# Retention: row tiles for the sample frames, and an earlier split of a quarter of the next head's weights

### What does this kernel compute?

```python
u = jnp.einsum('bcjhd,jh,bcjhv->cbhdv', kc, k_decay, vc)
chunk_decay = jnp.exp(cl * log_g)[None, :, None, None]

def step(s, u_c):
    return chunk_decay * s + u_c, s

s_final, s_prev = lax.scan(step, s0, u)
inter = jnp.einsum('bcihd,ih,cbhdv->bcihv', qc, q_decay, s_prev)
return (intra + inter).reshape(b, t, nh, dv), s_final
```

### What does the change do?

The queries of the sample tile stand in tiles of 32 columns that hold two samples' places, so each of the eight matmuls with the old states writes one quarter of the output's rows. The masked copy of v holds four sets instead of eight, and the update takes the upper 64 rows and the lower 64 rows in one matmul each. The first quarter of the next head's weights is rounded in the sixth step of a head and subtracted in the seventh; odd heads hold it in a second buffer. In a head's first step the work of the two steps before now stands after the second slice, as in the other steps.

```diff
--- before.py
+++ after.py
@@ -53,6 +53,7 @@
 HEAD_W = 2 * P + 6
 BY_DVE, BY_ACT = (0, 1, 2), (3, 4, 5, 6)
 RING = 4
+EARLY = 5
 ON_PE, LAST_ORDER = (1, 3, 5, 7), (0, 2, 1, 4, 3, 6, 5, 7, 8)
 STEPS = RH * T
 ATT_SPLITS, ATT_GROUPS = 6, T + 3
@@ -79,7 +80,7 @@
     blk = (i[None, :] // NS) == (i[:, None] // NS)
     parts = {
         "ident": np.eye(P),
-        "rows_b": (i[:, None] // NS) == np.arange(NB)[None, :],
+        "rows_q": (i[:, None] // NS) % 4 == np.arange(4)[None, :],
         "same": blk,
         "other": np.where(blk, 0, NEG),
         "rep16": (i[:, None] < NS) & ((i[None, :] % NS) == i[:, None]),
@@ -274,13 +275,21 @@
         v_rows = [a[:, 2 * P:3 * P] for a in qkv]
         gate, k_dec, scoreT, o_rows, o_norm = ([take(P) for _ in range(2)] for _ in range(5))
         state = [take(P) for _ in range(2)]
-        q_zero, v_zero, s_old = (take(NB * P, "p (b c) -> p b c", b=NB) for _ in range(3))
+        s_old = take(NB * P, "p (b c) -> p b c", b=NB)
+        q_zero, v_four = take(NB * 32, "p (b c) -> p b c", b=NB), take(4 * P, "p (m c) -> p m c", m=4)
         stats, mv, inv_sd = [take(6) for _ in range(2)], [take(2) for _ in range(2)], [take(2) for _ in range(2)]
 
         head_c, head_g = [take(HEAD_W) for _ in range(2)], [take(P) for _ in range(2)]
         kdec, qdec, cdec = ([a[:, 2 * P + 2 * n:2 * P + 2 * n + 2] for a in head_c] for n in range(3))
         reached = [take(n // 4).bitcast(mybir.dt.uint8) for n in SCORES]
+        early_hi, early_lo = (take_rounded(2 * 512, "p (k n) -> p k n", k=2) for _ in range(2))
         back_to(mark)
+
+        def head_hi(h, k):
+            return early_hi[:, k, :] if h % 2 and k < 2 else w_hi[:, k, :]
+
+        def head_lo(h, k):
+            return early_lo[:, k, :] if h % 2 and k < 2 else w_lo[:, k, :]
 
 
 
@@ -853,8 +862,7 @@
             pool.wait_ge(idx_out, 32)
             pool.wait_ge(bias_out, 16)
             pool.memset(q_zero, 0.0).then_inc(pool_set, 1)
-            pool.memset(v_zero, 0.0).then_inc(pool_set, 1)
-            pool.wait_ge(pool_set, 4)
+            pool.wait_ge(pool_set, 3)
             pool.wait_ge(consts_late_in, 16)
             for n in range(STEPS + 1):
                 h, t, b = n // T, n % T, n % 2
@@ -876,8 +884,8 @@
                         if h:
                             pool.wait_ge(u_ps, n - TP)
                         pool.wait_ge(proj_copied, n + 1)
-                        pool.tensor_tensor(v_zero, v_rows[b].unsqueeze(1).broadcast_to([P, NB, P]),
-                                           C("rows_b").unsqueeze(2).broadcast_to([P, NB, P]), ALU.mult).then_inc(vzero_done, 1)
+                        pool.tensor_tensor(v_four, v_rows[b].unsqueeze(1).broadcast_to([P, 4, P]),
+                                           C("rows_q").unsqueeze(2).broadcast_to([P, 4, P]), ALU.mult).then_inc(vzero_done, 1)
                 if n >= 1:
 
                     pool.wait_ge(var_done, n)
@@ -1035,7 +1043,8 @@
             def high_weights(h, chunks=range(4)):
                 act.wait_ge(w_raw_in, 64 * h + 64)
                 for c in chunks:
-                    nc.scalar.copy(w_hi[:, 2 * c:2 * c + 2, :], w_raw[:, 2 * c:2 * c + 2, :]).then_inc(w_hi_done, 1)
+                    to = early_hi if h % 2 and c == 0 else w_hi[:, 2 * c:2 * c + 2, :]
+                    nc.scalar.copy(to, w_raw[:, 2 * c:2 * c + 2, :]).then_inc(w_hi_done, 1)
 
             for u, (j, h) in enumerate(passes):
                 act.wait_ge(idx_done, u + 1)
@@ -1121,7 +1130,7 @@
                     if step:
                         act.wait_ge(proj_done, step)
                     if 0 < step < STEPS:
-                        high_weights(step // T)
+                        high_weights(step // T, range(1, 4))
                     elif step:
                         high_rows(0, w4_first)
                         high_queries(0, w4_first)
@@ -1139,6 +1148,8 @@
                     nc.scalar.copy(qkT[(step - 1) % 2], bank(6, 0, 2 * P)).then_inc(qkT_done, 1)
                 if searches:
                     signs(BY_ACT[2:]).then_inc(signs_done, 1)
+                if step % T == EARLY and step < STEPS - T:
+                    high_weights(step // T + 1, (0,))
                 if step > STEPS:
                     if step == STEPS + 1:
                         act.wait_ge(proj_rot, STEPS)
@@ -1449,8 +1460,9 @@
             def low_weights(h, chunks=range(4)):
                 for c in chunks:
                     v.wait_ge(w_hi_done, 4 * h + c + 1)
-                    nc.vector.tensor_tensor(w_lo[:, 2 * c:2 * c + 2, :], w_raw[:, 2 * c:2 * c + 2, :],
-                                            w_hi[:, 2 * c:2 * c + 2, :].bitcast(F32), ALU.subtract).then_inc(w_lo_done, 1)
+                    early = h % 2 and c == 0
+                    hi, lo = (early_hi, early_lo) if early else (w_hi[:, 2 * c:2 * c + 2, :], w_lo[:, 2 * c:2 * c + 2, :])
+                    nc.vector.tensor_tensor(lo, w_raw[:, 2 * c:2 * c + 2, :], hi.bitcast(F32), ALU.subtract).then_inc(w_lo_done, 1)
 
             v.wait_ge(consts_late_in, 16)
             for u, (j, h) in enumerate(passes):
@@ -1547,9 +1559,9 @@
                     if t == TP:
 
                         v.wait_ge(qkT_done, n + 1)
-                        v.wait_ge(pool_set, 4)
-                        nc.vector.tensor_copy(bass.AP(q_zero.tensor, 0, [[NB * P, P], [P + NS, NB], [1, NS]]),
-                                              qkT[b][:, 0:P].rearrange("p (b c) -> p b c", b=NB)).then_inc(qzero_done, 1)
+                        v.wait_ge(pool_set, 3)
+                        nc.vector.tensor_copy(bass.AP(q_zero.tensor, 0, [[NB * 32, P], [64, NB // 2], [32 + NS, 2], [1, NS]]),
+                                              qkT[b][:, 0:P].rearrange("p (j m c) -> p j m c", j=NB // 2, m=2)).then_inc(qzero_done, 1)
                 if 1 <= step <= STEPS:
 
                     n = step - 1
@@ -1564,7 +1576,9 @@
                     nc.vector.tensor_tensor(qk_s[b].rearrange("p (m h c) -> p m h c", m=2, h=2), swapped, sines,
                                             ALU.mult).then_inc(proj_rot, 1)
                 if step % T == 0 and 0 < step < STEPS:
-                    low_weights(step // T)
+                    low_weights(step // T, range(1, 4))
+                if step % T == EARLY + 1 and step < STEPS - T:
+                    low_weights(step // T + 1, (0,))
                 if step == STEPS:
                     low_rows(0, w4_first)
                 if step == STEPS + 1:
@@ -2140,8 +2154,10 @@
                     pe.wait_ge(state_done, TP * h + TP)
                     pe.wait_ge(qzero_done, h + 1)
                     pe.wait_ge(s_old_in, 16 * h + 16)
-                    for c in range(NB):
-                        last = nc.tensor.matmul(bank(1, 0, P), q_zero[:, c, :], s_old[:, c, :], start=False, stop=c == NB - 1)
+                    for m in range(2):
+                        for j in range(NB // 2):
+                            last = nc.tensor.matmul(bank(1, 0, P)[32 * j:32 * j + 32, :], q_zero[:, 2 * j + m, :], s_old[:, 2 * j + m, :],
+                                                    start=False, stop=m == 1)
                 last.then_inc(o_ps, 1)
                 if t == 0 and h:
                     pe.wait_ge(s_new_done, h)
@@ -2150,8 +2166,10 @@
                     nc.tensor.matmul(bank(2, 0, P), k_dec[b], v_rows[b], start=True, stop=True).then_inc(u_ps, 1)
                 else:
                     pe.wait_ge(vzero_done, h + 1)
-                    nc.tensor.matmul(bank(2), k_dec[b], v_zero[:, 0:4, :], start=True, stop=True)
-                    nc.tensor.matmul(bank(3), k_dec[b], v_zero[:, 4:8, :], start=True, stop=True).then_inc(u_ps, 1)
+                    for r in range(2):
+                        own = slice(64 * r, 64 * r + 64)
+                        last = nc.tensor.matmul(bank(2 + r), k_dec[b][own, :], v_four[own], start=True, stop=True)
+                    last.then_inc(u_ps, 1)
 
             def turn_out(n):
                 pe.wait_ge(on_done, n + 1)
@@ -2204,7 +2222,7 @@
                     if 2 <= step <= STEPS + 1:
                         outputs(step - 2)
 
-                if t == 0 or step >= STEPS:
+                if step >= STEPS:
                     earlier()
                 if 2 <= step < STEPS:
                     pe.wait_ge(silu_done, step - 1)
@@ -2212,10 +2230,11 @@
                     if t == 0 and k % 2 == 0:
                         pe.wait_ge(w_hi_done, 4 * h + k // 2 + 1)
                         pe.wait_ge(w_lo_done, 4 * h + k // 2 + 1)
-                    nc.tensor.matmul(bank(4 + b), hT_hi[:, k, rows], w_hi[:, k, :], start=k == 0, stop=False)
-                    nc.tensor.matmul(bank(4 + b), hT_hi[:, k, rows], w_lo[:, k, :], start=False, stop=False)
-                    last = nc.tensor.matmul(bank(4 + b), hT_lo[:, k, rows], w_hi[:, k, :], start=False, stop=k == KD - 1)
-                    if k == 1 and t:
```

(5 more changed lines are left out.)

### Where does the old version spend its time?

One profiled execution on the slowest core, in us unless ns is written; L12 is line 12 of the kernel. 1 busy time (PEld: TensorE's weight loads), 2 busy tenths in 40 slices (PEclk: granted clock), 3 DMA queues, 4 the chain that ended last, 5 costly groups with the idle time before them and its releaser, 6 DMA issues.

```text
span 1260.7 us, 18112 instructions
## 1 busy us (share of the span) xinstructions
PE 1142.6 (91%) x6481; PEld 945.7 (75%) x6481; DVE 857.2 (68%) x1763; ACT 693.4 (55%) x1191; POOL 237.4 (19%) x276
## 2 busy tenths in 40 slices
PE   5997889999999999999999779997699999999955
PEld 4984577887878897888988557886578888888832
DVE  6539868787878676534232543365899999999935
ACT  6347578686868333243433432212478888888822
POOL 1320033324342200000000000000223333333111
PEclk9999899999999899999999899999699999999978
DMA  8352030404030233422423715013599999999757
GB/s 276 45 118 26 29 97 1 109 2 109 1 86 2 57 99 91 109 78 75 126 67 86 240 52 213 34 50 118 226 372 389 399 392 391 393 390 396 293 199 280
DMA packets 129536, 205.35 MB, mean 163 GB/s; under 512 B 17396, under 2 KB 102804, under 8 KB 117156
## 3 DMA queue, kind: packets, MB, share of 16 engines
q1 hardware_dynamic: 114852, 177.61, 40.7%
q0 software_dynamic: 12864, 21.02, 5.3%
q10 hardware_dynamic: 1728, 5.51, 1.1%
HBM read 182.03 MB, written 34.37 MB: 172 GB/s over the span
## 4 chain that ended last, share of the span: by engine, by line
PE 77%; DVE 11%; DMA 4%; ACT 3%; issue 3%; SPq 1%; POOL 0%; DVEq 0%; POOLq 0%; ACTq 0%
PE psum L2215 5%; PE psum L2217 5%; PE psum L2216 5%; PE psum L2490 4%; PE psum L2488 4%; PE psum L2489 4%; DVE place L1465 3%; PE psum L2363 3%; PE psum L2365 3%; PE psum L2188 3%; PE psum L2364 3%; PE psum L2190 2%; PE psum L2189 2%; PE psum L2507 2%; PE psum L2509 2%
## 5 line engine op out<-in xcount | busy, mean ns | idle before, releaser
L1883 DVE TENSOR_TENSOR place<-place,place 128x2048 fp32r<-128x2048 f32 x64 | 146.2, 2286 | 8.6 <-ACT place L1257 8.6
L1082 ACT ACTIVATE place<-place,place 128x768 uint8<-128x768 f32 (+3 forms) x128 | 125.5, 983 | 6.8 <-DVE place L1496 6.8
L2215 PE MATMUL psum<-place,place 128*128 128x512 f32 x288 | 123.0, 427 | 3.0 <-DVE place L1452 2.9
L1257 ACT CAST place<-place 128x2048 fp32r<-128x2048 f32 x64 | 122.1, 1911 | 0.0
L2217 PE MATMUL psum<-place,place 128*128 128x512 f32 x288 | 114.0, 396 | 0.0
L2216 PE MATMUL psum<-place,place 128*128 128x512 f32 x288 | 113.5, 394 | 0.0
L2488 PE MATMUL psum<-place,place 128*128 128x512 f32 x256 | 106.8, 417 | 0.0
L2490 PE MATMUL psum<-place,place 128*128 128x512 f32 x256 | 101.8, 398 | 0.0
L2489 PE MATMUL psum<-place,place 128*128 128x512 f32 x256 | 100.8, 394 | 0.0
L2188 PE MATMUL psum<-place,place 128*128 128x256 f32 x288 | 87.8, 305 | 3.4 <-ACT place L1104 3.4
L893 POOL TENSOR_TENSOR place<-place,place 128x1 f32<-128x1 f32 x9 | 5.1, 566 | 428.7 <-DVE place L1843 428.7
(11 more groups left out here) (332 smaller groups left out, 3120.5 us busy)
## 6 DMA issues: line engine op xcount, KB each, us to landing
place<-in_w_gate SPq DMA_DIRECT2D x32, 1024.0 KB, 7.7
place<-in_w_up SPq DMA_DIRECT2D x32, 1024.0 KB, 10.0
place<-in_w_down SPq DMA_DIRECT2D x32, 1024.0 KB, 11.0
place<-in_w_in SPq DMA_DIRECT2D x28, 512.0 KB, 6.5
place<-expert_out SPq DMA_DIRECT2D x9, 1024.0 KB, 13.2
place<-in_cache_attn_k SPq DMA_DIRECT2D x32, 256.0 KB, 3.3
place<-in_cache_attn_v SPq DMA_DIRECT2D x32, 256.0 KB, 3.4
place<-in_x_prompt SPq DMA_DIRECT2D x3, 1536.0 KB, 6.9
```

The costliest lines, as they stand in the source:

```text
L1082: last = nc.scalar.activation(reached[j], score[j], ACT.Sign, bias=pivot.bitcast(F32)[:, j:j + 1], scale=-1.0, accum_out=minus[:, j - BY_A ...
L1257: nc.scalar.copy(w_gu_hi[e % 2][:, :, ks, :], w_gu[e % 3][:, :, ks, :]).then_inc(w_hi_done, 1)
L1883: nc.vector.tensor_tensor(w_gu_lo[e % 3][:, :, ks, :], w_gu[e % 3][:, :, ks, :], w_gu_hi[e % 2][:, :, ks, :].bitcast(F32), ALU.subtract).t ...
L2215: nc.tensor.matmul(bank(4 + b), hT_hi[:, k, rows], w_hi[:, k, :], start=k == 0, stop=False)
```

### How long did it take before?

| | |
|---|---|
| median of 3 runs | 1264.91 us (1263.85 to 1265.64) |
| span of the profiled execution | 1260.7 us |
| TensorE (PE) busy in the span | 1142.6 us (91%) |
| VectorE (DVE) | 857.2 us (68%) |
| ScalarE (ACT) | 693.4 us (55%) |
| GpSimd (POOL) | 237.4 us (19%) |
| the chain that ended last | PE 77%, DVE 11%, DMA 4%, ACT 3% |

### What did the forecast say?

TensorE was taken to bound the retention stage. Borders 5.0, quarters 4.8 and halves 3.4 less 1.2 us for the subtraction gave 12.0 us saved: likeliest 1253.0 us, range 1248.5 to 1260.0.

### What happened to the run time?

Faster: a run takes 1.1% less time than it did.

The changed kernel takes 1251.13 us, the median of 4 runs (1248.73 to 1253.72), against 1265.28 us of the kernel before on the same chip, the median of 4 runs. The ratio is 0.989, with a 95% interval of 0.9872 to 0.9909: 11.5 to 16.2 us less. The profiled executions span 1246.9 us and 1260.7 us, 13.8 us apart.

The account below looks back on a forecast made before the run.

Parts of the forecast that it names:

- the borders: Three borders between heads: the early-split quarter's six matmuls fill TensorE's wait for weights, 1.7 us each, 5.0 us for three.
- the sample rows: Sample step of four heads: products with old states and updates overlap as smaller tiles, saving 4.8 + 3.4 us.
- The quarters: Products with old states in each sample step: sixteen overlapping passes of 128 columns take 0.6 us, saving 1.2 us.
- The halves: Two updates in each sample step: if the two halves overlap, which no row showed, another 0.86 us is saved.
- GpSimd's masked copy: Copy of v for the sample step: it halves with the update and stays off the path; no time counted.
- The added subtraction: Seventh step of three heads: VectorE's extra subtraction may come out 0.4 to 0.6 us late, 1.2 us in all.
- The fear that every step of the search would pay 0.4 us: Split delays GpSimd's rotation sum and transposes, 27 steps at 0.4 us; tiled matmuls don't overlap: 1270.7 us; slower had 0.06.
- The gain arrives whole: End of the retention stage: attention behind it is TensorE work that follows at once, so the whole gain should arrive.

### Why was the prediction right, and which terms were off?

The forecast was 1253.0 us, from a sum of 12.0 us; the kernel took 1251.13 us, 14.15 us less than before. The main cause is matmul time that the array no longer spends one behind the other, and a wait that is filled. In the profiled executions the first steps of the heads give 4.7 us, the three sample steps inside the stage 5.0 us and the last head's sample 1.9 us; the added subtraction takes back 0.4 us and the other steps 0.2. This is 11.0 us. Of the rest, up to the 13.8 us between the two profiled executions, 2.3 us go with TensorE's clock and 0.5 us was not traced. That the time came within 1.9 us of the forecast is in part luck: the terms for the borders and the sample rows were too large by 1.6 us together, the price of the subtraction too large by about 0.6 us, and the 2.8 us on top were in no term.

**The borders: right in mechanism and size.** The forecast was that the first quarter's six matmuls would fill TensorE's wait and the second quarter's would start where the first had, for 1.7 us at each border. Measured: the second quarter starts 3.35 us into the step, the first had at 3.34, and the step falls from 9.45 to 7.88 us, 1.57 us. It is the early split that does this: with the work of the earlier steps put back ahead of the first matmul, the step took 8.0 us.

**The quarters: right.** Sixteen passes of 128 columns were priced at 0.6 us by the scores' quarters of an earlier stage; they took 0.57 us, against 1.79 before.

**The halves: the term that was sized too large.** The two updates were to fall by 0.86 us, to one update's time. They fell by 0.66, from 1.72 to 1.06 us. The trace shows the overlap: the first passes of the two halves start 6 ns apart, and so do the second passes, but these start 0.53 us behind the first, where full passes followed each other at 0.43 us. A further 0.1 us goes at the entry: before, the products' weights were loaded from 226.85 us, under the matmuls ahead of them and 0.11 us before their own first one; now load and first matmul start together. From the kernel before and, behind it, after:

```profile
226.85 1.87 PEld L2144 LDWEIGHTS psum<-place,place 128*128 128x128 f32 x16
226.96 1.95 PE L2144 MATMUL psum<-place,place 128*128 128x128 f32 x16
...
230.03 0.19 PEld L2215 LDWEIGHTS psum<-place,place 128*128 128x128 f32 x1 [0.24 <-issue]
230.06 0.80 PE L2215 MATMUL psum<-place,place 128*128 128x512 f32 x1
```

```profile
225.67 0.38 PEld L2159 LDWEIGHTS psum<-place,place 128*32 128x32 f32 x16
225.67 0.65 PE L2159 MATMUL psum<-place,place 128*32 128x128 f32 x16
...
226.25 0.30 PEld L2171 LDWEIGHTS psum<-place,place 64*128 64x128 f32 x4 [0.20 <-issue]
226.25 1.13 PE L2171 MATMUL psum<-place,place 64*128 64x512 f32 x4
...
227.31 0.19 PEld L2234 LDWEIGHTS psum<-place,place 128*128 128x128 f32 x1 [0.76 <-issue]
227.31 0.50 PE L2234 MATMUL psum<-place,place 128*128 128x512 f32 x1
```

At each change of tile shape (32 columns, then 64 rows, then the full array) no weights are loaded ahead. The Trainium skill, page "TensorEngine Tiling (Array Packing)", section Key Properties, says that a change of the tiling mode drains TensorE; the first two of these starts agree with it. The third can't tell, as the full matmul behind the updates had its weights loaded only 0.03 us ahead before, too. A last 0.1 us goes at the way out: from the first update's start to the second full matmul behind the updates it is 1.40 us, 0.56 less than the 1.96 before. So a sample step gave 1.7 us and not the 2.06 of the sum.

**GpSimd's masked copy: true as said, and too little said.** The forecast had it halve and stay off the path. In the changed kernel it does. But it stays off only because it halved. With the early split alone, and the copy 1024 columns wide, TensorE came to the sample's outputs 1.57 us earlier and waited there: the sample step grew from 9.8 to 10.2 us in each of the first three heads. With the whole change but the copy kept wide, the sample step took 8.59 instead of 8.15 us. The missed step is this coupling; it didn't hurt, as both parts came together.

**The added subtraction: the cost was sized too large.** 1.2 us in all was foreseen, by VectorE running late; 0.4 us came. VectorE's wait for ScalarE at the end of the step, 0.74 us before, is gone in the seventh step and so took up part of its 1.2 us, and one step later the wait stood at 0.77 us again. What TensorE felt came through GpSimd, whose sum for the rotation runs beside the subtraction. This is the seventh step of the first head after the change:

```profile
197.31 1.22 DVE L1465 TENSOR_TENSOR place<-place,place 128x1024 fp32r<-128x1024 f32 x1
...
197.53 1.60 POOL L873 TENSOR_TENSOR place<-place,place 128x256 f32<-128x256 f32 x1 [4.03 <-DVE place L1576]
...
199.19 0.33 PE L2135 MATMUL psum<-place,place 128*128 128x128 f32 x1
```

The sum took 1.60 us where it takes 0.74 in a step without a subtraction, ended at 199.13, and the transposes that need it started at 199.19: late by 0.1 us. The fear that every step of the search would pay 0.4 us did not come true: only this step has the new subtraction, and all the steps without a changed part grew by 0.2 us together.

**The gain arrives whole.** The forecast was that the attention behind it follows at once. With TensorE's 6481 instructions of both traces set side by side in order, the changed kernel leads by 11.7 us where the retention stage ends and never by less afterwards.

**What came on top: the clock, which the sum didn't have.** The last head's stretch runs from its last product of queries and keys to its last output's transpose, 12.98 us before and 10.22 after. In it the granted clock stood at half, the 1.2 GHz level, for 5.4 us before (the last part of 6.8 us at half) and 3.4 us after. Ahead of the fall, from 410.0 to 416.5 us in the kernel before, TensorE was busy for 5.54 of 6.5 us at full clock. Windows of the kernel before, and of the changed one behind it (busy us of PE, PEld, DVE, ACT, POOL, then the granted clock):

```profile
419.20:432.30 13.10, 12.55 (x74) 11.39 (x75) 6.21 (x17) 0.97 (x4) 3.60 (x4) 0.79 0.12 33
```

```profile
410.10:420.50 10.40, 9.98 (x75) 8.70 (x75) 6.25 (x18) 1.00 (x5) 2.82 (x4) 0.84 0.15 41
```

The tiles' share is seen where the stretch is compared at one clock. With 5.4 us at half clock it took 12.98 us in the kernel before and 11.09 with the sample rows' tiles alone; with none, 11.46 with the early split alone and 9.57 with all of the change and the wide copy. Both pairs give 1.89 us for the tiles. The other 0.87 us of the 2.76 is the clock's. At full clock, in the second pair, which has the wide copy in both kernels, TensorE also idled 0.5 us ahead of an output's transpose; in the first pair and in the changed kernel it did not. Later, in the attention, the kernel before has two stretches of 3.4 us at half clock and the changed one has one; the lead grows there from 11.8 to 13.2 us, and by 0.5 us more up to the end, for which no cause was traced. The clock was at half in other places in each profiled kernel (for 6.2 us of the last head's stretch, where the changed kernel had only the order of the earlier work put back), and the four runs after spread over 5.0 us, so what exceeds 11 us can't be promised; whether a shorter stage makes such stretches rarer is not shown.

### What carries over to other kernels?

Read a step's length from the starts of one instruction that ends it, in every repetition: it showed effects of 0.1 us that the times of whole executions, 5 us apart, can't. When TensorE waits for a batch of prepared weights, preparing the first part early can give back that part's matmuls (here 1.57 us of the forecast 1.7 at each border), and where the work of the two earlier steps stood in the order mattered little here (0.1 us). Before you speed up the engine on the path, look at what the engines beside it finish just in time: here GpSimd's copy had little slack, and one part of the change would have lost 0.4 us of 1.6 without the other.

### What did the runs show of the hardware?

- Matmuls on tiles of 128 rows by 32 columns, fp32: four at a time start within 20 ns, sixteen passes of 128 columns took 0.57 us where sixteen full ones took 1.79, a factor of 3.1. Two halves of 64 rows on 512 columns took 1.06 us for four passes, against 1.72 in full form, a factor of 1.6.
- GpSimd works slower beside VectorE's two-operand subtractions. Its sum of 256 columns took 1.58 us beside them and 0.74 without. Its masked copy of 1024 columns took 2.88 us at the border where its first 1.1 us ran beside the last subtraction, and 1.89 where it began behind it; the copy of 512 columns took 2.02 and 1.04 us. The gap is 1.0 us in both widths. The Trainium skill, page "SBUF — State Buffer", section "SBUF: two separate sides", says that a GpSimd instruction that reads SBUF and a VectorE instruction with two SBUF operands lock a shared pair of ports against each other for a whole instruction. The longer spans agree with it, though spans on GpSimd are rough. So the earlier quarter also shortens GpSimd's queue at the border.
